# Values' products in two groups a unit, squares on Pool, and side work moved into the grouped-query heads

**Profile.** The page is one execution under the profiler, slowest core; times in us unless marked ns, Lnnn a source line. Parts: engine busy times, 40 slices in busy tenths (PEclk is TensorE's granted clock), DMA queues, the critical chain, the costliest instruction groups (busy, mean ns, idle before and its releaser), DMA issues. The chain is left out here.

```text
span 1569.2 us, 21322 instructions
## 1 busy us (share of the span) xinstructions
PE 1321.3 (84%) x6616; PEld 942.8 (60%) x6616; DVE 960.4 (61%) x1354; ACT 745.6 (48%) x1225; POOL 358.0 (23%) x322
## 2 busy tenths in 40 slices
PE   7798798889999999878888789952799999999930
PEld 1575476756666665434444477752588888888830
DVE  0828875255555555788888545546563457789827
ACT  0435562156555666777767411111442346678612
POOL 0320402032000000335446523221011211212104
PEclk9899899979999999999998789975799999999975
DMA  8410201150000000123310042213654679899925
GB/s 343 133 55 34 72 27 59 36 198 8 8 8 9 1 16 1 28 96 123 108 60 2 6 177 94 94 53 127 278 160 120 207 242 325 327 344 397 336 35 206
DMA packets 68693, 194.33 MB, mean 124 GB/s; under 512 B 26352, under 2 KB 29424, under 8 KB 56464
## 3 DMA queue, kind: packets, MB, share of 16 engines
q1 hardware_dynamic: 62112, 169.77, 28.7%
q0 software_dynamic: 6512, 23.66, 6.4%
HBM read 163.05 MB, written 30.36 MB: 123 GB/s over the span
## 5 line engine op out<-in xcount | busy, mean ns | idle before, releaser
L977 DVE TENSOR_REDUCE NB<-ps 128x1 f32<-128x1280 f32 x128 | 190.6, 1489 | 72.6 <-PE ps L1095 50.4
L1114 PE MATMUL ps<-ident,EX 128*128 128x128 f32 x960 | 155.4, 286 | 22.9 <-DVE KB L966 4.4
L1114 PEld LDWEIGHTS ps<-ident,EX 128*128 128x128 f32 x960 | 111.1, 145 | 72.1 <-issue 48.1
L1551 DVE TENSOR_TENSOR wlo<-wraw,whi 128x1024 fp32r<-128x1024 f32 x112 | 133.4, 1225 | 22.5 <-ACT whi L1651 16.5
L1785 PE MATMUL ps<-whi,xTh 128*128 128x512 f32 x352 | 140.5, 399 | 4.8 <-DVE xTl L1715 4.8
L1785 PE MATMUL ps<-whi,xTl 128*128 128x512 f32 x352 | 138.5, 393 | 0.0
L1651 ACT ACTIVATE whi<-wraw 128x1024 fp32r<-128x1024 f32 x112 | 117.9, 1060 | 43.2 <-PE ps L1785 30.3
L1785 PE MATMUL ps<-wlo,xTh 128*128 128x512 f32 x352 | 138.3, 393 | 0.0
L879 ACT ACTIVATE EX<-ps,NB 128x1024 f32<-128x1024 f32 x96 | 107.0, 1114 | 1.1
L1125 PE MATMUL ps<-wt,V 128*64 128x256 f32 x640 | 104.9, 406 | 0.0
L481 PE MATMUL ps<-whi,xhi 128*128 128x512 f32 (+1 forms) x224 | 91.6, 409 | 12.7 <-POOL wlo L244 12.6
(11 more groups left out here) (280 smaller groups left out, 2884.8 us busy)
## 6 DMA issues: line engine op xcount, KB each, us to landing
wraw<-in_wexp SPq DMA_DIRECT2D x84, 1024.0 KB, 9.5
wraw<-in_w_in SPq DMA_DIRECT2D x32, 256.0 KB, 3.8
row_h<-in_ada_w SPq DMA_DIRECT2D x4, 2048.0 KB, 8.3
row_l<-in_ada_w SPq DMA_DIRECT2D x4, 2048.0 KB, 8.1
adar<-in_ada_w SPq DMA_DIRECT2D x2, 3072.0 KB, 18.3
xraw<-in_xT SPq DMA_DIRECT2D x4, 1280.0 KB, 20.9
row_l<-in_w_out SPq DMA_DIRECT2D x2, 2048.0 KB, 12.6
xt<-in_x SPq DMA_DIRECT2D x8, 512.0 KB, 3.5
```

The source lines that it names most:

```text
L977: dve.tensor_reduce(NB[:, t % 4:t % 4 + 1], flat[:, T:2 * T] if t % 2 else flat[:, 0:T], AX.X, ALU.max, negate=True).then_inc(a2["mx_d"], 1)
L1114: mm = pe.transpose(ps[:, bank(slot), b * 256 + a * P:b * 256 + (a + 1) * P], EX[:, (2 * n + a) % 4, kt * P:(kt + 1) * P], ident[:, :])
L1551: eng.tensor_tensor(wlo4[:, u, :], wraw4[:, u, :], whi4[:, u, :].bitcast(F32), ALU.subtract).then_inc(a4[name], 1)
```

**Old kernel.**

| what | value |
|---|---|
| median of 3 runs | 1575.05 us |
| the profiled execution's own time; its span | 1571.0 us; 1569.2 us |
| busy over the span: PE, DVE, ACT, POOL | 1321.3, 960.4, 745.6, 358.0 us |
| PE busy in 460 to 520 us (grouped-query), granted clock | 58.18 of 60 us, 1.00 |
| values' products L1125, all units | 640 instructions, 104.9 us busy |
| transposes of the weights L1114 | 960 instructions, 155.4 us busy |
| copies to wt: VectorE L1012, ScalarE L895 | 128 of 685 ns, 112 of 594 ns |

**Task.**

```python
# grouped-query: 8 heads, 2 key/value heads, for each block of 128 queries
s = jnp.einsum('bkgqd,bksd->bkgqs', qblk, k).astype(jnp.float32) * scale
p = jax.nn.softmax(s, axis=-1).astype(v.dtype)
o = jnp.einsum('bkgqs,bksd->bkgqd', p, v)
# differential: 4 heads, two maps m of width 32, values of width 64
s = jnp.einsum('bhmqd,bhmsd->bhmqs', qblk, k).astype(jnp.float32) * scale
p = jax.nn.softmax(s, axis=-1)
w = (p[:, :, 0] - lam * p[:, :, 1]).astype(v.dtype)
o = jnp.einsum('bhqs,bhsd->bhqd', w, v)
yc_l = merge_heads(rms_norm(oc_l, diff_subln_g) * (1.0 - lam_init))
# the modulation, of which the attention stage makes the last four of six row vectors
mod_l = (silu_c @ ada_w[li] + ada_b[li])[:, None, :]
out_l = jnp.concatenate([ya_l, yb_l, yc_l], axis=-1) @ w_out
```

**Change tried.**

`wt` grows from three buffers to five, and TensorE takes the values' products in two groups a unit: the last two of the unit before in step 1, the first three of this unit in step 4. In differential units the copy of step 1 goes from VectorE to ScalarE. The squares of a differential output go from VectorE to Pool, into two buffers; VectorE adds them up two units later. The eight modulation rows go from the first three differential heads to grouped-query heads 0 to 3, two a head, and the second half of w_out is split in grouped-query units 20 to 26.

```diff
@@ -532,7 +532,7 @@
         KB = sb("KB", [P, 4, T], F32R, p2)
         subg = sb("subg", [P, DV], F32, p2)
         rst = sb("rst", [P, 2, ST * DH], F32, p2)
-        sq = sb("sq", [P, 2, DV], F32, p2)
+        sq = sb("sq", [P, 2, 2, DV], F32, p2)
         st = sb("st", [P, 4, 4, P], F32, p2)
         raw = sb("raw", [P, TT, GD], F32, p2)
         NB = sb("NB", [P, 4], F32, p2)
@@ -546,7 +546,7 @@
         sel = sb("sel", [P, 32], F32, p2)
         rpart = sb("rpart", [P, 512], F32, p2)
         EX = sb("EX", [P, 4, T], F32, p2)
-        wt = sb("wt", [P, 3, 512], F32, p2)
+        wt = sb("wt", [P, 5, 512], F32, p2)
         E1a = sb("E1a", [P, T], F32, p2)
         E1b = sb("E1b", [P, T], F32, p2)
         p2.close()
@@ -554,7 +554,7 @@
 
         a2 = {n: sem(n) for n in (
             "rowv_out", "adab_in", "row_in0", "row_in1", "wo_in0", "wo_in1", "wo_hi", "wo_lo", "bc_rdy", "lam_e",
-            "raw_in", "k0_in", "rep_d", "pt_full", "hi_d", "dve_free", "act_free", "sq_d", "sg_d", "s_mm", "mx_d", "es_d", "e_d", "c_d", "sc_d", "add_d",
+            "raw_in", "k0_in", "rep_d", "pt_full", "hi_d", "dve_free", "act_free", "sq_d", "ssq_d", "sg_d", "s_mm", "mx_d", "es_d", "e_d", "c_d", "sc_d", "add_d",
             "pv_mm", "ot_d", "subg_in", "sub_st", "sn_d")}
         NROW = 8
         HEADS = GH + DH
@@ -615,8 +615,8 @@
 
             return [r for r in range(first_turn[n // 4], first_turn[n // 4 + 1]) if hosts[r][1] == (n % 4) * NSTEP + j]
 
-        ROWS = {GH: ((0, 4, 6), (1, 11, 13), (2, 17, 19)), GH + 1: ((3, 4, 6), (4, 11, 13), (5, 17, 19)), GH + 2: ((6, 4, 6), (7, 11, 13))}
-        SPLITS = (8, 10, 12, 14, 4 * (GH + 2) + 3, 4 * (GH + 3), 4 * (GH + 3) + 1, 4 * (GH + 3) + 2)
+        ROWS = {h: ((2 * h, 4, 6), (2 * h + 1, 13, 15)) for h in range(4)}
+        SPLITS = (8, 10, 12, 14, 20, 22, 24, 26)
 
         def row_parts_at(n, j):
 
@@ -651,7 +651,7 @@
                     count += 1
         SLOTS = count
 
-        BY_ACT = ((0, 2, 4), (3,))
+        BY_ACT = ((0, 2, 4), (1, 3))
         copied_by_act = {slot_step[NSTEP * n + j] for n in range(UNITS) for j in range(NSTEP) if j in BY_ACT[n >= DU]}
         dve_count = [sum(x not in copied_by_act for x in range(slot + 1)) for slot in range(SLOTS)]
 
@@ -802,8 +802,12 @@
 
             def gain(n):
 
+                pool.wait_ge(a2["dve_free"], free_count(slot_back[n]))
+                if n - DU >= 2:
+                    pool.wait_ge(a2["ssq_d"], n - DU - 1)
+                y = unit_out(n)
+                pool.tensor_tensor(sq[:, n % 2, :, :], y, y, ALU.mult).then_inc(a2["sq_d"], 1)
                 pool.wait_ge(a2["sq_d"], n - DU + 1)
-                y = unit_out(n)
                 pool.tensor_tensor(y, y, subg[:, :].unsqueeze(1).broadcast_to([P, 2, DV]), ALU.mult).then_inc(a2["sg_d"], 1)
 
             def add_maps(n, a):
@@ -890,9 +894,9 @@
                 if not by_act(slot_step[u]):
                     return
                 act.wait_ge(a2["pt_full"], slot_step[u] + 1)
-                if u >= 3:
-                    act.wait_ge(a2["pv_mm"], u - 2)
-                act.activation(wt[:, u % 3, :], ps[:, bank(slot_step[u]), :], ACT.Copy).then_inc(a2["act_free"], 1)
+                if u >= 5:
+                    act.wait_ge(a2["pv_mm"], u - 4)
+                act.activation(wt[:, u % 5, :], ps[:, bank(slot_step[u]), :], ACT.Copy).then_inc(a2["act_free"], 1)
 
             def take(n):
 
@@ -995,11 +999,12 @@
                 dve.wait_ge(a2["pt_full"], slot + 1)
                 dve.tensor_tensor(ysm[:, 2 * (n % 4):2 * (n % 4) + 2, col:col + GD], ps[:, bank(slot), 0:2 * GD].rearrange("p (a d) -> p a d", a=2),
                                   RC[:, q:q + 2, 0:1].broadcast_to([P, 2, GD]), ALU.mult).then_inc(a2["dve_free"], 1)
-                if n >= DU:
-                    dve.wait_ge(a2["dve_free"], free_count(slot))
-                    y, at = unit_out(n), (n // 4 - GH) * ST + 2 * (n % 4)
-                    ch.link(dve.tensor_tensor(sq[:, :, :], y, y, ALU.mult))
-                    dve.tensor_reduce(rst[:, 0, at:at + 2], sq[:, :, :], AX.X, ALU.add).then_inc(a2["sq_d"], 1)
+
+            def squares(n):
+
+                at = (n // 4 - GH) * ST + 2 * (n % 4)
+                dve.wait_ge(a2["sq_d"], n - DU + 1)
+                dve.tensor_reduce(rst[:, 0, at:at + 2], sq[:, n % 2, :, :], AX.X, ALU.add).then_inc(a2["ssq_d"], 1)
 
             def step_by_dve(n, j):
 
@@ -1007,9 +1012,9 @@
                 if by_act(slot_step[u]):
                     return
                 dve.wait_ge(a2["pt_full"], slot_step[u] + 1)
-                if u >= 3:
-                    dve.wait_ge(a2["pv_mm"], u - 2)
-                dve.tensor_copy(wt[:, u % 3, :], ps[:, bank(slot_step[u]), :]).then_inc(a2["dve_free"], 1)
+                if u >= 5:
+                    dve.wait_ge(a2["pv_mm"], u - 4)
+                dve.tensor_copy(wt[:, u % 5, :], ps[:, bank(slot_step[u]), :]).then_inc(a2["dve_free"], 1)
 
             for r in range(first_turn[0]):
                 turn_lo(r)
@@ -1019,6 +1024,8 @@
                 for j in range(NSTEP):
                     if j == 3 and n:
                         output(n - 1)
+                    if j == 2 and n >= DU + 2:
+                        squares(n - 2)
                     for t in ended_at(n, j):
                         maximum(t)
                     if j in (1, 3) and n + 1 >= DU and n + 1 < UNITS:
@@ -1032,7 +1039,9 @@
                     step_by_dve(n, j)
             output(UNITS - 1)
 
-            dve.wait_ge(a2["sq_d"], UNITS - DU)
+            for n in (UNITS - 2, UNITS - 1):
+                squares(n)
+            dve.wait_ge(a2["ssq_d"], UNITS - DU)
             scale = (1.0 - LAM_INIT) ** -2
             dve.tensor_scalar(rst[:, 0, :], rst[:, 0, :], scale / DV, scale * EPS, ALU.mult, ALU.add).then_inc(a2["sub_st"], 1)
             dve.wait_ge(a2["sub_st"], 2)
@@ -1122,7 +1131,7 @@
                     pe.wait_ge(a2["ot_d"], n)
                 pe.wait_ge(free_sem(slot_step[u]), free_count(slot_step[u]))
                 for b in range(2):
-                    mm = pe.matmul(ps[64 * b:64 * b + 64, 7, 0:256], v[:, 2 * j + b, :], wt[:, u % 3, b * 256:(b + 1) * 256],
+                    mm = pe.matmul(ps[64 * b:64 * b + 64, 7, 0:256], v[:, 2 * j + b, :], wt[:, u % 5, b * 256:(b + 1) * 256],
                                    start=(j == 0), stop=(j == NSTEP - 1))
                 mm.then_inc(a2["pv_mm"], 1)
 
@@ -1152,9 +1161,12 @@
                     for r in row_sums_at(n, j):
                         row_sum(r)
                     turn_weights(n, j)
-                    u = NSTEP * n + j - 2
-                    if u >= 0:
-                        values(u)
+                    if j == 1 and n:
+                        values(NSTEP * n - 2)
+                        values(NSTEP * n - 1)
+                    if j == 4:
+                        for i in range(3):
+                            values(NSTEP * n + i)
             for u in (NSTEP * UNITS - 2, NSTEP * UNITS - 1):
                 values(u)
             turn_back(UNITS - 1)
```

**After the run.** The edit hardly moved the run time (-0.37%).

The changed kernel takes 1568.03 us (median of 5 runs, 1565.62 to 1570.93) against 1574.55 us of the kernel before in 5 runs: a ratio of 0.9963 with a 95% interval of 0.9946 to 0.9979, so 6.5 us faster where 38 us were forecast.

What follows compares the result with a forecast made beforehand. The prediction took TensorE as the grouped-query heads' limit and VectorE, busy 51 of 60 us, as the busiest engine in the differential heads. Its sum was -6 - 32 = -38 us, giving 1537 us, range 1513 to 1562 us.

Steps and rivals of the forecast that it cites:

- the direction: Whole kernel: faster by over 0.3% with chance 0.91, within 0.3% 0.04, slower 0.05.
- VectorE's lost work: Differential heads: squares, one copy a unit and the rows' two evictions leave VectorE; 2 us a unit counted, 32 us.
- The net of the grouped-query heads: Grouped-query heads: 29 us spared by grouping against 23 us for modulation rows, about -6 us.
- Grouping spares three swaps a unit, 29 us in all: Grouped-query heads: two product groups instead of five spare three swaps, about 0.3 us each, some 29 us over 32 units.
- Eight rows cost the grouped-query heads 23 us: Grouped-query heads: each modulation row costs TensorE 2.9 us for product and sum, 23 us for eight.
- Waits for bias rows: Grouped-query heads: a few us of waits, set against the net of about -6 us.
- The rows leave the differential heads: Differential heads: VectorE loses the rows' two evictions, counted within about 2.4 us of a 15 us unit.

Runs made afterwards that it cites:

- E1b: Not a run but a buffer: ScalarE writes exponentials to it, for which VectorE waits ahead of the ratio in the differential heads.

**Why the prediction was wrong: the direction held, most of the gain did not come.**

The kernel became 6.5 us faster (1574.55 to 1568.03 us) where 38 us were forecast, with a range that ended at 1562 us. The one part that gains much is the grouping of the values' products in the grouped-query heads: with it alone the kernel took 1554.78 us against 1572.36 us, 17.6 us less. The main cause of the small outcome is that two other parts of the change each use up more than half of this gain, and both together little more than either. One is the move of the modulation rows into those same heads, where TensorE hardly rests (58.18 of 60 us busy before). The other is the grouping in the differential heads, as long as the rows stand there. Undoing only one of them brings little (each time is given with that of the kernel before on the same chip). With the rows and the second half of the w_out split put back in the differential heads, the changed kernel took 1563.24 us against 1569.71 us, a ratio of 0.9942. With the differential products taken step by step again, it took 1564.92 us against 1569.71 us, a ratio of 0.9967. With both undone it took 1553.39 us against 1572.36 us, a ratio of 0.9873.

The step of the prediction that failed most is the largest term of its sum, the 32 us that VectorE's lost work was to take off the differential heads: moved alone, squares and copy took 3.5 us off. That the direction held is partly luck. The net of the grouped-query heads had the wrong sign, and the fall of the differential heads by 12.2 us came mostly from the rows leaving TensorE (14.0 us in the table below), of which the sum counted only the evictions on VectorE.

Runs that differ in one part give the sum, in us, from the stretches between outputs (1st to 32nd, 32nd to 48th) in one profiled execution each. In the four kernels that group the products there and have no rows there, the grouped-query stretch agrees within 0.3 us (294.5 to 294.8). Executions of one kernel lie up to 9.4 us apart in all, so the entries of 2 to 4 us for the differential heads are not clear of that by themselves:

| step, one after the other | grouped-query heads | differential heads |
|---|---|---|
| products grouped, in grouped-query units | 311.45 to 294.71: -16.7 | 237.77 to 241.04: +3.3 |
| squares on Pool, one copy more on ScalarE | 294.71 to 294.81: +0.1 | 241.04 to 237.55: -3.5 |
| rows and second half of the split moved | 294.81 to 321.57: +26.8 | 237.55 to 223.54: -14.0 |
| products grouped, in differential units too | 321.57 to 320.17: -1.4 | 223.54 to 225.54: +2.0 |
| all | +8.7 | -12.2 |

- **Grouping spares three swaps a unit, 29 us in all.** A swap is a change from transposes to products and back. The mechanism was right and the number of units too large. Plain units fell from 9.20 to 8.12 us, 0.36 us for each swap spared. The Trainium skill (TensorEngine Tiling (Array Packing), Key Properties) says that a change of the tiling mode drains TensorE; the trace agrees, with gaps of 0.17 us before and 0.39 us behind the products' 64-column weights, and none between 128-column loads of one score that follow each other. But the sum took 32 units alike, and a unit that turns the next head gained nothing (10.50 to 10.56 us): with no products between them, transposes of the next head's queries wait longer for VectorE's low parts of those queries. Those waits grew from 6.8 to 11.2 us in all over the grouped-query heads, eight waits in either kernel, or 0.55 us each, about half of what the spared swaps should have given. The last two units, in which the first differential head is turned, became 2.6 us longer in all (13.62 to 14.55 and 15.96 to 17.58 us). The gain was 16.7 us.
- **Eight rows cost the grouped-query heads 23 us.** The term was too small. A head's first row lengthened a unit by 3.11 us, about the 2.9 us of its product and sum, the second by 4.37 us, where TensorE also waited 0.31 and 0.70 us for VectorE to clear the row's banks. That makes 30 us for four heads, of which 26.8 us show in the stretch, since the first row comes ahead of the first output. Waits for bias rows, for which a few us were set aside, do not show: the only waits that end with a transfer in these heads are Pool's, for raw queries. So the net of the grouped-query heads, forecast at -6 us, was +8.7 us.
- **VectorE's lost work takes 2 us off each differential unit, 32 us.** This is the step that failed most. VectorE was busy 51.09 of 60 us and was taken for the limit, though TensorE was busy 50.99 us of the same 60. With squares and copy moved, and nothing else, its busy time fell by 20.3 us over the 16 units and the stretch by 3.5 us (with the grouping in all units: 22.2 and 3.7 us, 1568.51 to 1563.24 us in all). Both pairs had the rows in the differential heads; with the rows away the move was not measured apart. The freed time became waits of VectorE: from the kernel with the grouping in grouped-query units alone to the one with squares and copy moved as well, it waited longer for the scores of its maxima (L977, L981) and for the exponentials ahead of the ratio (L983, L987), and 5.8 us for Pool's squares, for which it had not waited before. The view of VectorE's waits over the differential stretch (total us, times, longest), first without the move, then with it:

```profile
DVE NB L977 <- PE ps L1098: 22.1, 28, 1.9
...
DVE SS L983 <- ACT E1b L879: 2.7, 6, 0.5
```

```profile
DVE NB L981 <- PE ps L1107: 30.8, 37, 2.9
DVE SS L987 <- ACT E1b L883: 9.7, 9, 1.4
```

Part of what holds the pace is a chain through three engines: a tile's maximum (1.49 us) needs the small part of its score, that score needs the small exponentials of the tile before, and those need that tile's maximum. In the kernel before, a maximum began 2.57 us after the one before it, though it takes 1.49 us; VectorE's copy of 0.68 us lay inside that wait. Rounds of 2.6 us or less are 18 of the 63 between the maxima of the differential heads, whose mean is 3.87 us; what sets the longer ones, in which outputs, ratios, turns and rows fall, was not measured apart. The timeline of the kernel before shows one round of it, maximum (L977), small exponentials (L871), small score (L1098), next maximum:

```profile
697.98 1.49 DVE L977 TENSOR_REDUCE NB<-ps 128x1 f32<-128x1280 f32 x1 [0.48 <-PE ps L1098]
...
699.51 0.47 ACT L871 ACTIVATE E1a<-ps,NB 128x256 f32<-128x256 f32 x1 [0.77 <-DVE NB L977]
...
700.13 0.19 PEld L1098 LDWEIGHTS ps<-KB,QB 96*128 96x128 f32 x1 [0.93 <-ACT E1a L871]
...
700.55 1.49 DVE L977 TENSOR_REDUCE NB<-ps 128x1 f32<-128x1280 f32 x1 [0.48 <-PE ps L1098]
```

The squares stood ahead of the ratio that scales the second map, on a path that looked binding because ScalarE waited 1.52 us at its end. Taken away, they left a wait of 1.45 us for an exponential in the same place. Nor were the 1.36 us VectorE's own work: the two squares of the kernel before that had no addition of Pool beside them took 0.29 us each. In the changed kernel the last step of the second map's ratio stands beside Pool's addition instead, and lasts 0.49 to 1.03 us there, where it takes 0.22 us by itself.

- **The rows leave the differential heads.** Only their evictions on VectorE were counted. What they gave back there was 14.0 us with the products step by step, against 26.8 us that they took from the grouped-query heads: per row that is 1.8 us, less than the 2.9 us of its product and sum, which fits a row's work running in part in idle time of TensorE; in a stage where TensorE hardly rests, all of it counts. With the grouping in all units, the rows are worth as much in one stage as in the other: 25.5 us fewer in the differential heads, 25.7 us more in the grouped-query heads.
- **The grouping in the differential heads was left out of the sum.** It costs next to nothing there with the rows away (2.0 us, ratios of 0.9967 without and 0.9963 with it), and 13.5 us with the rows in place (237.55 to 251.00 us). With the grouping alone on the kernel before, everywhere, the grouped-query heads became 16.8 us shorter, the differential heads 16.9 us longer, and the time was 1568.51 us against 1569.71 us. The traces show a wait for a PSUM bank that a product no longer fills (1.52 us instead of 0.73), and three products in a lump ahead of the score that the next maximum waits for (1.44 us instead of 0.58; the maximum waits 1.05 us instead of 0.48). The granted clock was lower as well (0.87 against 0.92), and how the 13.5 us divide between the two was not measured.
- **The clock does not hold the missing 20 us, as far as one run shows.** TensorE's granted clock over the differential heads fell from 0.93 to 0.87 with the change. Extra TensorE work in its idle places brought it to 0.94, and the stretch went from 225.5 to 228.3 us. In the last head alone, which has no turns, it went from 46.5 to 44.4 us. So at most some 2 us hang on the clock there, and perhaps less: the kernel with both parts undone took 44.5 us in that head at 0.85, without added work. In the heads with turns the added work hides what the clock may be worth.

In one place a longer time does go with a lower clock. With the grouping in grouped-query units alone, the first differential head took 3.9 us longer (63.44 to 67.35 us), which is most of the +3.3 us in the table. All of it lies in the head's first two units (18.43 to 20.84 and 15.92 to 17.43 us), over which the granted clock was 0.78 instead of 1.00, with 0.50 for 12 us on end. Why it fell there is open.

The split of w_out moved together with the rows, but the stretches part the two. All of the 26.8 us lie in the four heads that took rows; the two heads that took splits took 34.96 and 42.13 us both with and without them. In the differential heads the three that gave up the rows, and one split, fell by 15.3 us in all, and the last, which gave up three splits alone, rose by 1.3 us.

**What to carry to other kernels.**

Work that fills a wait in one stage is not free in another: before moving it, read whether the engine that carries it rests there, by the spacing of units and by what ends its waits, not by the busy share alone. Grouping like instructions pays where that engine sets the pace, and costs where each of them filled a wait for a small ring of buffers and where the lump then stands ahead of a chain of other engines. A busy share of 85% is no proof of a limit: look for the spacing of the one repeated instruction that everything waits for, and ask whether the removed work lies inside that spacing. And undo the parts of a change in pairs as well as one by one: here two parts used up the same gain, so undoing either alone hid what it cost.

**What the runs showed of the hardware.**

Some VectorE instructions with operands in SBUF lasted until Pool's addition beside them ended. The ratio's last step took 0.22 us by itself and 1.03 us at 822.83 us, where it ended at 823.86 us, just behind Pool's addition, which the next lines, of the timeline after, end at 823.83 us:

```profile
820.78 3.05 POOL L818 TENSOR_TENSOR EX<-EX,E1a 128x256 f32<-128x256 f32 x2 [7.28 <-ACT E1a L889]
822.83 1.03 DVE L989 SCALAR_TENSOR_TENSOR CC<-SS,lam,RC 128x1 f32<-128x1 f32 x1
```

Of the 15 such steps on record that began beside an addition in the differential heads of the changed kernel, 13 ended 0.01 to 0.03 us behind it. The reduction and the reciprocal just ahead, beside the same addition, kept their 0.16 and 0.17 us. The squares of the kernel before did nearly what the last step did: one of 1.36 us on VectorE ended at 708.41 us, Pool's addition beside it at 708.27 us, while two squares with no addition beside them took 0.29 us; on Pool they take 0.39 us. So part of what VectorE's rows show as busy looks like waiting for Pool.

TensorE's granted clock fell in places behind idle parts, and stretches of several us at half speed followed. Such a part was not always followed by a fall: in the kernel before, TensorE was busy 0.31 us of 673 to 675 us, and the clock stayed at 1.00. In one differential unit of the changed kernel, TensorE was busy 1.22 and 1.07 of 2 us, then wholly busy at 0.50, the 1.2 GHz level. The view of busy time by stretches of 2 us (the stretch, its length, the busy time and instructions of PE, PEld, DVE, ACT and POOL, the granted clock, the DMA share and rate):

```profile
818.00:820.00 2.00, 1.22 (x9) 1.08 (x9) 1.89 (x3) 1.97 (x5) 0.00 (x0) 1.00 0.00 0
820.00:822.00 2.00, 1.07 (x5) 1.10 (x6) 0.98 (x3) 1.97 (x4) 1.22 (x2) 0.61 0.00 0
822.00:824.00 2.00, 2.00 (x10) 1.48 (x10) 1.50 (x4) 1.00 (x4) 1.84 (x1) 0.50 0.00 0
824.00:826.00 2.00, 2.00 (x10) 1.12 (x12) 1.85 (x2) 1.93 (x4) 0.67 (x1) 0.50 0.00 0
```
